# Squares of queries, keys and outputs on VectorE, and taps kept away from three more thirds of a block per head pair

### What is the reference?

```python
def _l2norm(x):
    return x * lax.rsqrt(jnp.sum(x * x, axis=-1, keepdims=True) + NORM_EPS)
...
q = _l2norm(qkv[..., OFF_Q:OFF_K].reshape(b, l, GDN_HEADS, GDN_DK)) * (GDN_DK ** -0.5)
k = _l2norm(qkv[..., OFF_K:OFF_V].reshape(b, l, GDN_HEADS, GDN_DK))
...
o = o * lax.rsqrt(jnp.mean(o * o, axis=-1, keepdims=True) + NORM_EPS) * gdn_norm.astype(jnp.float32)
...
cv = _causal_dwconv(u_pad, conf_dw_w) + conf_dw_b      # 31 taps over 512 channels
cv = jax.nn.silu(_layernorm(cv, conf_ln_g, conf_ln_b))
```

### What was edited?

`nsq` and `osq`, which ScalarE computed with its Square function, become products of a tensor with itself on VectorE, in the same thirds. Thirds 1, 2 and 3 of each head pair are marked busy beside 4 to 13.

```diff
-    busy = {start + k for start in GDN_STARTS for k in range(4, 14)}
+    busy = {start + k for start in GDN_STARTS for k in range(1, 14)}
...
 (ScalarE)
-                if step == "nsq":
-                    act.wait_ge(s["qkv_ready"], 6 * (g + 1))
-                    act.wait_ge(s["sample_ready"], g + 1)
-                    if g >= 2:
-                        wait_drained(act, f"s2.{g - 2}")
-                        wait_drained(act, f"o.{g - 2}")
-                    tell(A(nsq[:], qkvT[:, 6 * g:6 * g + 4, :], ACT.Square), "nsq")
-                elif step == "skq":
+                if step == "skq":
...
-                elif step == "osq":
-                    tell(A(osq[:], oT[:, 2 * g:2 * g + 2, :], ACT.Square), "osq_ready")
...
 (VectorE)
+                elif step == "nsq":
+                    if g >= 2:
+                        wait_drained(dve, f"s2.{g - 2}")
+                        wait_drained(dve, f"o.{g - 2}")
+                    x = qkvT[:, 6 * g:6 * g + 4, :]
+                    tell(v.tensor_tensor(nsq[:], x, x, ALU.mult), "nsq")
+                elif step == "osq":
+                    wait_drained(dve, name("o"))
+                    wait_drained(dve, name("ob"))
+                    x = oT[:, 2 * g:2 * g + 2, :]
+                    tell(v.tensor_tensor(osq[:], x, x, ALU.mult), "osq_ready")
```

### What did one profiled run look like?

How to read it: one execution, slowest core, us unless ns; L and a number is a source line. 1 busy time by engine, 2 the same in 40 slices (tenths; PEclk the granted TensorE clock), 3 DMA queues, 4 the chain that set the end, 5 groups by cost and what they waited for, 6 DMA issues and landing times.

```text
span 1403.3 us, 21395 instructions
## 1 busy us (share of the span) xinstructions
PE 1330.4 (95%) x8267; PEld 741.4 (53%) x8267; DVE 476.4 (34%) x1203; ACT 290.6 (21%) x681; POOL 26.8 (2%) x66
## 2 busy tenths in 40 slices
PE   8999989999999999999999999898998999999996
PEld 7877767778884443443443434344343444534355
DVE  3676978653245121121122121221112121111224
ACT  4645454533031110110100000000010000101033
POOL 3001000000000000000000000000000000000000
PEclk9999999999999999999999999999999999999998
DMA  7325244454877999999999999999999999999961
GB/s 222 140 92 150 98 137 167 125 223 147 344 260 308 383 419 422 420 421 421 421 420 420 421 422 421 420 422 421 421 420 421 421 421 414 422 421 421 421 284 32
DMA packets 86699, 463.21 MB, mean 330 GB/s; under 512 B 11119, under 2 KB 29328, under 8 KB 33502
## 3 DMA queue, kind: packets, MB, share of 16 engines
q1 hardware_dynamic: 86246, 461.07, 81.9%
q10 hardware_dynamic: 352, 0.76, 0.2%
HBM read 455.78 MB, written 6.68 MB: 330 GB/s over the span
## 4 chain that ended last, share of the span: by engine, by line
PE 59%; DMA 20%; SPq 9%; DVE 7%; ACT 2%; issue 2%; POOL 0%; DVEq 0%; ACTq 0%; POOLq 0%
PE bank L1264 19%; DMA ring<-in_w_gate_up 14%; PE bank L1309 10%; PE bank L1070 9%; SPq L638 8%; PE bank L1204 4%; DMA ring<-in_w_down 4%; PE bank L1118 3%; PE bank L1334 2%; DVE lent L2062 2%; PE bank L1153 2%; PE bank L1377 2%; DMA dedicated<-in_w_gate_up 2%; PE bank L1318 1%; PE bank L1250 1%
## 5 line engine op out<-in xcount | busy, mean ns | idle before, releaser
L1264 PE MATMUL bank<-ring,lent 128*64 128x512 f32 (+1 forms) x1832 | 386.4, 600 | 33.7 <-DMA ring<-in_w_gate_up 33.2
L1264 PEld LDWEIGHTS bank<-ring,lent 128*64 128x64 f32 (+1 forms) x1832 | 120.5, 131 | 248.7 <-issue 247.0
L1070 PE MATMUL bank<-lent,ring 128*128 128x264 f32 x896 | 223.3, 393 | 5.1 <-DVE big L2082 1.6
L1309 PE MATMUL bank<-ring,lent 128*64 128x512 f32 (+1 forms) x928 | 182.7, 594 | 3.1 <-DMA ring<-in_w_down 3.1
L1070 PEld LDWEIGHTS bank<-lent,ring 128*128 128x128 f32 x896 | 162.4, 190 | 38.1 <-issue 7.6
L1733 ACT ACTIVATE big<-big 128x256 f32<-128x256 f32 x64 | 26.7, 417 | 508.3 <-DVE big L2233 508.3
L1309 PEld LDWEIGHTS bank<-ring,lent 128*64 128x64 f32 (+1 forms) x928 | 58.0, 129 | 112.4 <-issue 111.0
L2233 DVE TENSOR_SCALAR big<-bank 128x256 f32<-128x256 f32 x64 | 27.0, 422 | 265.0 <-PE bank L1264 265.0
L1204 PE MATMUL bank<-st,big 88*128 88x128 f32 x768 | 88.9, 275 | 0.6 <-ACT pair_space L1739 0.5
L1204 PEld LDWEIGHTS bank<-st,big 88*128 88x128 f32 x768 | 87.2, 192 | 3.0 <-issue 1.6
L2189 DVE CAST selector<-eye_order 64x64 fp32r (+3 forms) x30 | 4.6, 186 | 246.7 <-PE bank L1264 246.7
(11 more groups left out here) (442 smaller groups left out, 1378.9 us busy)
## 6 DMA issues: line engine op xcount, KB each, us to landing
ring<-in_w_gate_up SPq DMA_DIRECT2D x205, 1024.0 KB, 23.6
ring<-in_w_down SPq DMA_DIRECT2D x100, 1024.0 KB, 23.8
ring<-in_w_in SPq DMA_DIRECT2D x28, 1024.0 KB, 4.9
dedicated<-in_w_gate_up SPq DMA_DIRECT2D x13, 1024.0 KB, 24.1
dedicated<-in_w_down SPq DMA_DIRECT2D x9, 1024.0 KB, 24.1
late<-in_w_gate_up SPq DMA_DIRECT2D x8, 1024.0 KB, 23.3
outputs<-in_w_gate_up SPq DMA_DIRECT2D x7, 1024.0 KB, 23.7
lent<-in_w_gate_up SPq DMA_DIRECT2D x7, 1024.0 KB, 21.0
```

Of the source, the lines that this page charges most:

```text
L1070: last = mm(b[:, 0:T], w[:, k, o:o + P], aT[:, k, :], start=k == 0, stop=k == KD - 1)
L1264: last = mm(bank[q][lo:hi, :], x_slots[:, 4 * half + k, lo:hi], w, start=False, stop=half == 1 and k == 3)
L1309: last = mm(bank[4 + t][lo:hi, :], hT[:, m, lo:hi], w, start=m == 0, stop=m == KD - 1)
```

### What were the times without the change?

| | |
|---|---|
| median of 3 runs | 1405.11 us (1404.0 to 1406.19) |
| the profiled execution: time, and span | 1405.26 us, 1403.3 us |
| TensorE busy | 1330.4 us, 95% |
| VectorE busy | 476.4 us, 34% |
| ScalarE busy | 290.6 us, 21% |
| TensorE's granted clock from 28 to 425 us | 1.00 |
| VectorE busy in 140 to 205, 205 to 272, 272 to 336 us | 52.26 of 65, 53.49 of 67, 35.36 of 64 us |
| ScalarE in the same stretches | 35.20, 31.18, 29.31 us |
| TensorE in the same stretches | 60.25, 61.73, 63.25 us |
| `nsq` on ScalarE, 128x1056 | 4 times, 1.08 us each |
| `osq` on ScalarE, 128x528 | 4 times, 0.64 us each |
| convolution taps on VectorE, 128x256 | 120 times 0.485 us, from 90.0 to 291.1 us |

### What happened to the run time?

The edit hardly moved the run time (+0.39%).

The changed kernel takes 1410.67 us (median, 1408.85 to 1411.63) against 1404.73 us for the kernel before in the same comparison: a ratio of 1.0039, 95% interval 1.0027 to 1.0051, so about 5.9 us slower.

The account below looks back on a forecast made before the run. TensorE's in-order stream was taken to set the end of the 60 to 336 us stretch, with later stages following; 2.6 + 1.3 + 0.4 - 0.2 = +4.1 us gave 1409.2 us, between 1405.5 and 1411.5.

Parts of the forecast that it names:

- the end of the convolution: Branch convolution: four sample taps fall behind the last state update, finishing at 311.7 us; TensorE wants them at 309.06 us: +2.6 us.
- the second junction: Second meeting of head pairs: the 1.26 us square stands ahead of the conv tap ScalarE's sigmoid awaits: +1.3 us.
- the last junction: After the last head pair's steps: the output square is done earlier, -0.2 us.
- The wait itself: TensorE's wait for the convolution's result before its mean, wanted at 309.06 us, finished at 311.7 us: +2.6 us.
- The sum: Delays of TensorE at the convolution's end and the junctions: 2.6 + 1.3 + 0.4 - 0.2 = +4.1 us.
- third junction: Third meeting of head pairs: the smaller square comes about 0.4 us late for TensorE.
- The first stayed: First meeting of head pairs: forecast to stay as it was, with no term in the sum.
- The square's price: On VectorE, a product of the same 128x1056 shape takes 1.26 us, against 1.08 us for the square on ScalarE.
- the sum passes on whole: Later stages follow TensorE's releases of buffers, so the +4.1 us reaches the kernel's end undiminished.
- The way to the other side: ScalarE, 1.7 us lighter before each junction, starts logarithms sooner at two, end's delay hidden: about 1402 us; faster 0.07.

### Why was the prediction right, and what it left out?

The forecast was a slower kernel, by 4.1 us, because the end of the convolution would come too late for TensorE (2.6 us) and VectorE's square of queries and keys would stand ahead of a convolution tap at the second junction, where one head pair's last steps meet the next one's first (1.3 us). The kernel became 5.9 us slower, for these reasons and one more.

**The main cause is the late end of the branch convolution.** Keeping the taps away from three more thirds per head pair moved twelve of them behind the last junction and the four sample taps behind the last state update. VectorE finished at 314.1 us what TensorE, which follows the timetable in its order, wanted at 311.3 us. With the taps moved and both squares left on ScalarE the kernel took 1409.28 us, 4.5 us more than before; with the squares moved and the taps left it took 1405.67 us, 0.9 us more and within the noise. So the part of the change that was meant to make room cost most of the loss. Nor did the room help the squares: by the traces the second junction cost TensorE 1.0 us with the taps left and 1.3 us with the taps moved.

**The wait itself was sized well.** Forecast were 2.6 us, worked out from the timetable's thirds, the 2.85 us of the state update and 1.36 us for a sample tap; the trace after shows a wait of 2.86 us, and 2.85 us with both squares left on ScalarE. Both ends of the wait came over 2 us later than forecast, by the delay of the junctions, which leaves their distance as it was. The missing 0.3 us is the state update, which stood behind the last four convolution taps (303.74 to 305.79 us).

**The term that was missing is the clock behind the wait.** The sum counted the wait at its length alone. After the 2.86 us pause TensorE's granted clock fell to 0.50, and the way from the mean's start to the head pair's next step took 5.80 us instead of 4.11 us: 1.7 us more. With the pause filled by matmuls whose result is thrown away, the clock stayed at 1.00, the same way took 4.11 us again, and the kernel took 1408.75 us, 1.9 us less than the changed one. The Trainium skill, in "TensorE: Matmul & The Clock Gate" (Part 1, "What's actually happening"), says that "the default state is throttled, and activity releases the throttle"; the trace agrees, with 0.50 behind the pause and 1.00 where the pause was filled. The kernel before had shown such a fall: behind two waits of 1.53 and 1.27 us near 461 us its granted clock was 0.50.

With this term the forecast would have been 5.8 us, beside the measured 5.9 us; that they lie so close is partly luck. What the two profiles show adds up to more: 0.3 us in the first head pair, 1.3 and 0.6 us at the second and third junction, 2.9 us for the wait and 1.7 us for the clock, less 0.4 us at the last junction, is 6.4 us, as much as the two profiled executions lie apart (1411.63 and 1405.26 us). And the clock cost 2.8 to 2.9 us behind a pause of the same length in two other kernels.

**The junctions came as forecast, but a bit dearer.** The first stayed, as said: TensorE was 0.3 us late ahead of it and behind it. Those 0.3 us arose in the first head pair, for which the sum had no term; up to there the kernel with the filled pause is the same program and was 0.1 us late, so that part of it is scatter. The second cost 1.3 us, as said. The third cost 0.6 us instead of 0.4 us, and the last gave back 0.4 us instead of 0.2 us. The mechanism was right: with the square of queries and keys back on ScalarE, and the rest of the change kept, TensorE stood ahead of the convolution's mean where it had stood before. The way the delay took was in part another one. The forecast let it run over the tap that ScalarE's sigmoid waits for. The square of outputs stands behind that tap on VectorE, TensorE waited 1.94 us for it, and ScalarE's logarithms came 0.80 us behind the product that TensorE makes of it, 0.1 us after ScalarE itself was free. At the third junction they came 0.79 us behind that product, and there the profile names it as what ScalarE waited for. So at the second junction the two ways ended within 0.1 us of each other. Both begin behind the square of queries and keys, which is why taking that one away took the delay away: TensorE's wait fell to 0.29 us.

The square's price was right too: 1.26 us on VectorE. The Trainium skill gives (N+151)/0.96 ns for an addition of two float32 tensors ("VectorE: DVE Perf Modes", "The TRN2 errata"); for 1056 elements that is an estimate of 1257 ns, and the trace of this product agrees.

**That the sum passes on whole** was right for the changed kernel: TensorE was 6.4 us late at the projection's end and as late behind the experts' stretch, by the profiles. It is not so in every profile: where only the squares moved, 1.4 us became 0.4 us, and where the pause was filled, 4.5 us became 3.4 us. In both, about 1.0 us went near 461 us, where the granted clock from 459 to 480 us was 0.92 and not 0.84 as in the kernel before and the changed one. So the profiled execution of the kernel before had lost time there that these two had not. What decides how long the clock stays low was not tested.

**The way to the other side**, ScalarE starting its logarithms earlier, did not occur, since ScalarE does not decide there: at the second junction it waited 4.12 us for VectorE's convolution tap instead of 1.11 us.

### What carries over to other kernels?

Before work is kept out of a stretch, see where a rule that spreads it puts it instead, and who wants the last piece: twelve taps and four sample taps, some 11 us of VectorE's work, moved towards a deadline that had 11 us of air, the sample taps fell behind a state update of 2.85 us, and the deadline was missed. Work taken from an engine that waits (ScalarE) and given to the one it waits for (VectorE) made the wait longer here, from 1.11 to 4.12 us, and made TensorE 1.3 us late at that junction, although VectorE is busy for only 34% of the span. A pause of TensorE is to be counted with the slower matmuls behind it; where a pause cannot be avoided, matmuls without use in it are a cheap way to find out what the clock costs.

### What did the runs show of the hardware that was not expected?

- A single pause of 2.85 us in an otherwise full TensorE took the granted clock from 1.00 to 0.50. Between 28 and 425 us of the kernel before TensorE's longest waits were 1.6 us and its clock stayed at 1.00; a wait of 1.94 us at the changed kernel's second junction left it at 1.00 too. Two waits of 1.53 and 1.27 us with 0.5 us of matmuls between them, near 461 us of the kernel before, took it to 0.50.
- Pauses of the same length cost different amounts: behind 2.86 us the low clock cost 1.7 us, behind 2.85 and 2.84 us in two other kernels it cost 2.9 and 2.8 us. It set in about 0.8 us after the pause's end in the first and within the pause in the other two. What decides this was not tested.
